# Expert tasks of a two-block model, cut into one step of 512 and three steps of 1024 hidden columns

## The edit

A task keeps its 42 units of 1 MB, its 504 weight matmuls and its 36 transposes, but not their order. It has one step of 512 columns (two gate and two up units, as before) and three of 1024, each with four gate units and four up units of two row chunks by 1024 columns. A down unit now holds, for each partition, two neighbouring rows of the weight, so that a partition's 8 KB lie together in memory; gate and up rows are read in runs of 4 KB instead of 2 KB. DVE writes the product in the order that fits the paired rows. A step of 1024 columns has two halves: two SiLUs, two products, two groups of four transposes and two splits, one behind the other on each engine. Gate sums lie in PSUM banks 2 and 3, up sums in 6 and 7, turned products in 0 and 1. The inner loops over steps are written out; one loop over the tasks is left. The two adds of earlier results per token half are moved behind the products of the last task's first two wide steps, and the computing of slot positions behind the first wide step.

```diff
+HALVES = 7
+WIDE = ((4, 8, 22), (14, 18, 34), (26, 30, 38))
...
-        moe_down_v = I["moe_w_down_2"][0].rearrange("e (k p) n -> p e k n", p=P)
+        moe_down_v = I["moe_w_down_2"][0].rearrange("e (b p r) n -> p e b (r n)", p=P, r=2)
...
-                    two(0, moe_gate_v, slice(0, WB), 7 * i)
-                    two(2, moe_up_v, slice(0, WB), 7 * i)
-                    with sp.Fori(1, 7) as j:
-                        n = 7 * i + j - 1
-                        two(4, moe_gate_v, bass.ds(j * WB, WB), n)
-                        two(6, moe_up_v, bass.ds(j * WB, WB), n)
-                        down(8, j * 4 - 4, n)
-                    down(4, 24, 7 * i + 6)
+                    for half in range(2):
+                        rows_of(half, moe_gate_v, 4 * half, 4, slice(0, WB))
+                    for half in range(2):
+                        rows_of(2 + half, moe_up_v, 4 * half, 4, slice(0, WB))
+                    for j, (gate_u, up_u, down_u) in enumerate(WIDE):
+                        cols = slice(WB + j * D, WB + (j + 1) * D)
+                        for q in range(4):
+                            rows_of(gate_u + q, moe_gate_v, 2 * q, 2, cols)
+                        for q in range(4):
+                            rows_of(up_u + q, moe_up_v, 2 * q, 2, cols)
+                        first = 0 if j == 0 else 4 * j - 2
+                        for q in range(first, 4 * j + 2):
+                            down(12 + q if j == 0 else WIDE[j - 1][2] + q - first, q)
+                    for q in range(4):
+                        down(38 + q, 10 + q)
...
+                def wide_step(i, j, start=False):
+
+                    gate_u, up_u, down_u = WIDE[j]
+                    for u in range(gate_u + 2, up_u + 2):
+                        split_hi(act, M0 + u, 7 * i)
+                    silu(i, 2 * j + 1, start)
+                    silu(i, 2 * j + 2, start)
+                    for h in (0,) if j == 0 else (2 * j - 1, 2 * j):
+                        product_hi(i, h)
+                    for u in range(up_u + 2, WIDE[j + 1][0] + 2 if j < 2 else down_u - 2):
+                        split_hi(act, M0 + u, 7 * i)
...
+                def product(i, h):
+
+                    dve.wait_ge(m_silu, HALVES * i + h + 1)
+                    if h == 0:
+                        dve.wait_ge(unit_used, used(M0 + 3, 7 * i))
+                    elif h % 2:
+                        dve.wait_ge(unit_used, used(M0 + WIDE[h // 2][1] + 3, 7 * i))
+                    nc.vector.tensor_tensor(m_act[:, h % 2, :].rearrange("p (b r q) -> p b q r", b=2, r=2),
+                                            m_sg[:, h % 2, :].rearrange("p (b q r) -> p b q r", b=2, r=2),
+                                            ps[UP_BANK[h]][:, :].rearrange("p (b q r) -> p b q r", b=2, r=2),
+                                            ALU.mult).then_inc(m_mult, 1)
...
+                def wide_step_lo(i, j, added=None):
+
+                    gate_u, up_u, down_u = WIDE[j]
+                    for u in range(gate_u + 2, up_u + 2):
+                        split_lo(dve, M0 + u, 7 * i)
+                    for h in (0,) if j == 0 else (2 * j - 1, 2 * j):
+                        product_lo(i, h)
+                    for u in range(up_u + 2, up_u + 6):
+                        split_lo(dve, M0 + u, 7 * i)
+                    product(i, 2 * j + 1)
+                    product(i, 2 * j + 2)
+                    if added:
+                        added()
+                    for u in range(up_u + 6, WIDE[j + 1][0] + 2 if j < 2 else down_u - 2):
+                        split_lo(dve, M0 + u, 7 * i)
...
-                step_lo(1)
-                step_lo(2)
+                first_step_lo(0, True)
+                wide_step_lo(0, 0)
                 positions()
...
+                wide_step_lo(n_last, 0, lambda: row_add(0, 0))
+                row_add(0, 1)
+                wide_step_lo(n_last, 1, lambda: row_add(1, 0))
+                row_add(1, 1)
...
+                def wide(u, banks, rounds):
+
+                    for q in range(4):
+                        pe.wait_ge(lo_done, RAW * rounds + (M0 + u + q + 1))
+                        slot = (M0 + u + q) % SPL
+                        for k in range(2):
+                            kc = 2 * q + k
+                            for half in range(2):
+                                cols = slice(k * D + half * WB, k * D + (half + 1) * WB)
+                                last = mm3(ps[banks[half]][:, :], a0_hi[:, kc, 0:P], a0_lo[:, kc, 0:P], w_hi[:, slot, cols],
+                                           w_lo[:, slot, cols], kc == 0, kc == DC - 1)
+                        last.then_inc(unit_used, 1)
...
                 def task(i, more):
...
+                    pe.wait_ge(m_silu, HALVES * i + 3)
+                    wide(14, (2, 3), 7 * i)
+                    turn_product(i, 1)
+                    turn_product(i, 2)
+                    wide(18, (6, 7), 7 * i)
+                    for q in range(4):
+                        down_block(i, 22 + q, 1 + q // 2, q % 2)
```

More of the change, by code:

```diff
@@ L549, in block_kernel @@
         y_back = [[region(TMP + t * D, D) for t in range(T)], [region(9216 + t * D, D) for t in range(T)]]
-        m_sg, m_act, m_y = region(4096, 512), region(4608, 512), region(5120, D)
+        m_sg, m_act, m_y = region(2560, 2, 512), region(4096, 2, 512), region(5120, D)
+        m_line = region(4096, 512)
         m_row = m_y
@@ L555, in block_kernel, with product_at @@
         z_count, z_in, z_scale = m_rt[:, 23, 0:T], m_rt[:, 23, T:2 * T], m_rt[:, 23, 2 * T:3 * T]
-        FIRST_BANKS = (6, 7, 0, 1)
+        FIRST_BANKS, TOKEN_BANKS = (6, 7, 0, 1), (3, 7)
         def first_tokens(c):
             return ps[FIRST_BANKS[c // 2]][:, (c % 2) * P:(c % 2 + 1) * P]
+        GATE_BANK, UP_BANK = (2, 2, 3, 2, 3, 2, 3), (6, 6, 7, 6, 7, 6, 7)
+        def product_at(buf, h):
+            if h == 0:
+                return buf[:, 0:4, P:S]
+            at = 4 * ((h - 1) % 2)
+            cols = slice(0, P) if (h - 1) // 2 % 2 == 0 else slice(P, S)
+            return buf[:, at:at + 4, cols]
         m_one = a0_hi[:, 0:T, P:S]
@@ L856, in task_loads, with rows_of, down @@
                 def task_loads(expert, i):
[L858 to L866, removed]
-                    two(0, moe_gate_v, slice(0, WB), 7 * i)
-                    two(2, moe_up_v, slice(0, WB), 7 * i)
-                    with sp.Fori(1, 7) as j:
-                        n = 7 * i + j - 1
-                        two(4, moe_gate_v, bass.ds(j * WB, WB), n)
-                        two(6, moe_up_v, bass.ds(j * WB, WB), n)
-                        down(8, j * 4 - 4, n)
-                    down(4, 24, 7 * i + 6)
+                    def rows_of(u, src, k0, n, cols):
+                        moe_load(u, src[:, expert, k0:k0 + n, cols].rearrange("p a k n -> p (a k) n"), 7 * i)
+                    def down(u, block):
+                        moe_load(u, moe_down_v[:, expert, block:block + 1, :].rearrange("p a k n -> p (a k) n"), 7 * i)
+                    for half in range(2):
[13 more added lines that the diff above has]
+                        down(38 + q, 10 + q)
                 task_loads(slice(0, 1), 0)
@@ L1320, in tokens_hi, with product_hi @@
                         act.wait_ge(m_gather, 2 * i + b + 3)
-                        nc.scalar.activation(a0_hi[:, 4 * b:4 * b + 4, 0:P], ps[6 + b][:, :].rearrange("p (c s) -> p c s", c=4),
+                        nc.scalar.activation(a0_hi[:, 4 * b:4 * b + 4, 0:P],
+                                             ps[TOKEN_BANKS[b]][:, :].rearrange("p (c s) -> p c s", c=4),
                                              ACT.Copy).then_inc(m_ahi, 1)
-                def product_hi(n, at=0):
-                    act.wait_ge(m_tr, n + 1)
-                    nc.scalar.activation(a1_hi[:, at:at + 4, 0:P], ps[0][:, :].rearrange("p (c s) -> p c s", c=4),
+                def product_hi(i, h):
+                    act.wait_ge(m_tr, HALVES * i + h + 1)
+                    nc.scalar.activation(product_at(a1_hi, h), ps[h % 2][:, :].rearrange("p (c s) -> p c s", c=4),
@@ L1328, in product_hi @@
                                          ACT.Copy).then_inc(m_phi, 1)
[L1330 to L1352, removed]
+                def silu(i, h, start=False):
+                    if h == 0:
+                        act.wait_ge(unit_used, used(M0 + 1, 7 * i))
+                    elif h % 2:
+                        act.wait_ge(unit_used, used(M0 + WIDE[h // 2][0] + 3, 7 * i))
+                    if not start or h > 1:
+                        act.wait_ge(m_mult, HALVES * i + h - 1)
+                    nc.scalar.activation(m_sg[:, h % 2, :], ps[GATE_BANK[h]][:, :], ACT.Silu).then_inc(m_silu, 1)
@@ new lines, in first_step @@
+                def first_step(i, start=False):
+                    if not start:
+                        split_hi(act, M0 + 2, 7 * i)
+                    split_hi(act, M0 + 3, 7 * i)
```

(192 more changed lines are left out.)

## What the kernel has to compute

```python
def swiglu(t, w_gate, w_up, w_down):
    return jnp.matmul(jax.nn.silu(jnp.matmul(t, w_gate)) * jnp.matmul(t, w_up), w_down)

def moe_swiglu(h, w_router, w_gate, w_up, w_down):
    b, l, d = h.shape
    t = h.reshape(b * l, d)
    logits = jnp.matmul(t, w_router).astype(jnp.float32)
    top_val, top_idx = lax.top_k(logits, TOP_K)
    gates = jax.nn.softmax(top_val, axis=-1)
    combine = jnp.sum(jax.nn.one_hot(top_idx, N_EXPERTS, dtype=jnp.float32) * gates[..., None], axis=1)
    out = jnp.zeros((b * l, d), jnp.float32)
    for e in range(N_EXPERTS):
        y_e = swiglu(t, w_gate[e], w_up[e], w_down[e]).astype(jnp.float32)
        out = out + combine[:, e:e + 1] * y_e
    return out.reshape(b, l, d).astype(h.dtype)
```

## Where the time went without the edit

| | |
|---|---|
| time, median of three runs (lowest to highest) | 1824.47 us (1824.45 to 1824.8) |
| profiled execution: span from first to last instruction | 1822.7 us (its own device time is one of those above or close to them; the page gives the span alone) |
| busy: PE, DVE, ACT | 1806.8, 1500.1, 1265.1 us |
| granted TensorE clock, mean | 0.999 of full speed |
| expert tasks (result writes of POOL, and the last one) | 7 + 1 |
| loads of the expert stage | 336 of 1 MB, median 6.9 to 7.3 us from issue to landing |
| DMA between 980 and 1095 us | 385 GB/s |

### One profiled run, no edit

One profiled execution on the slowest core, in us unless ns is written; L12 is line 12 of the kernel. 1 busy time (PEld: TensorE's weight loads), 2 busy tenths in 40 slices (PEclk: granted clock), 3 DMA queues, 4 the chain that ended last, 5 costly groups with the idle time before them and its releaser, 6 DMA issues.

```text
span 1822.7 us, 26908 instructions
## 1 busy us (share of the span) xinstructions
PE 1806.8 (99%) x9194; PEld 1532.2 (84%) x9194; DVE 1500.1 (82%) x1858; ACT 1265.1 (69%) x1660; POOL 138.3 (8%) x230
## 2 busy tenths in 40 slices
PE   9999999999999999999999999999999999999998
PEld 8888888888888899888888888888888888888886
DVE  6686787778666688586999999999999999999998
ACT  6645565556544666666878778787787777877876
POOL 2040050000000000140230000000000000000100
PEclk9999999999999999999999999999999999999999
DMA  9433568554555555515899999999999999999994
GB/s 338 153 95 138 177 189 338 196 196 139 188 194 174 171 176 185 185 38 171 334 377 397 406 367 384 391 351 411 376 370 390 360 404 371 368 405 362 384 412 183
DMA packets 239645, 512.49 MB, mean 281 GB/s; under 512 B 11036, under 2 KB 58490, under 8 KB 239498
## 3 DMA queue, kind: packets, MB, share of 16 engines
q1 hardware_dynamic: 235634, 493.08, 74.3%
q0 software_dynamic: 3808, 18.38, 2.5%
q10 hardware_dynamic: 144, 0.26, 0.0%
HBM read 505.38 MB, written 12.07 MB: 284 GB/s over the span
## 4 chain that ended last, share of the span: by engine, by line
PE 96%; DVE 2%; ACT 1%; issue 0%; POOL 0%; DVEq 0%; POOLq 0%; ACTq 0%
PE ps L262 25%; PE ps L264 25%; PE ps L263 25%; PE ps L2574 9%; PE ps L2577 4%; PE ps L2849 1%; PE ps L2369 1%; PE ps L2732 1%; DVE w_lo L255 0%; PE ps L2827 0%; PE ps L2292 0%; PE ps L2313 0%; PE ps L2689 0%; PE ps L2789 0%; PE ps L2246 0%
## 5 line engine op out<-in xcount | busy, mean ns | idle before, releaser
L255 DVE TENSOR_TENSOR w_lo<-raw,w_hi 128x1024 fp32r<-128x1024 f32 x937 | 1104.2, 1228 | 125.3 <-ACT w_hi L246 124.0
L246 ACT ACTIVATE w_hi<-raw 128x1024 fp32r<-128x1024 f32 x938 | 941.8, 1055 | 243.5 <-PE ps L264 230.6
L262 PE MATMUL ps<-w_hi,a 128*128 128x512 f32 (+1 forms) x1216 | 480.5, 395 | 0.8 <-DVE arena L1929 0.7
L264 PE MATMUL ps<-w_hi,a 128*128 128x512 f32 (+1 forms) x1216 | 472.7, 389 | 0.0
L263 PE MATMUL ps<-w_lo,a 128*128 128x512 f32 (+1 forms) x1216 | 471.7, 388 | 0.0
L262 PE MATMUL ps<-w_hi,a_hi 128*128 128x512 f32 (+1 forms) x720 | 280.6, 390 | 0.3 <-DVE a_lo L440 0.3
L264 PE MATMUL ps<-w_hi,a_lo 128*128 128x512 f32 (+1 forms) x720 | 278.7, 387 | 0.0
L263 PE MATMUL ps<-w_lo,a_hi 128*128 128x512 f32 (+1 forms) x720 | 278.6, 387 | 0.0
L264 PEld LDWEIGHTS ps<-w_hi,a 128*128 128x128 f32 x1216 | 228.2, 188 | 47.9
L262 PEld LDWEIGHTS ps<-w_hi,a 128*128 128x128 f32 x1216 | 228.5, 188 | 47.1 <-issue 1.7
L263 PEld LDWEIGHTS ps<-w_lo,a 128*128 128x128 f32 x1216 | 228.7, 188 | 44.3
(11 more groups left out here) (398 smaller groups left out, 1447.3 us busy)
## 6 DMA issues: line engine op xcount, KB each, us to landing
raw<-in_moe_w_gate_dram SPq DMA_DIRECT2D x112, 1024.0 KB, 6.9
raw<-in_moe_w_up_dram SPq DMA_DIRECT2D x112, 1024.0 KB, 7.3
raw<-in_moe_w_down_dram SPq DMA_DIRECT2D x112, 1024.0 KB, 7.1
raw<-in_ssd_w_in_dram SPq DMA_DIRECT2D x24, 1024.0 KB, 5.1
raw<-in_w_ffn_in_dram SPq DMA_DIRECT2D x22, 1024.0 KB, 5.1
raw<-in_w_in_dram SPq DMA_DIRECT2D x21, 1024.0 KB, 7.1
raw<-in_w_ffn_out_dram SPq DMA_DIRECT2D x11, 1024.0 KB, 4.9
raw<-in_dense_w_gate_dram SPq DMA_DIRECT2D x11, 1024.0 KB, 5.3
```

Source lines behind the costliest of these rows:

```text
L246: nc.scalar.activation(w_hi[:, u % SPL, part], raw[:, u % RAW, part], ACT.Copy).then_inc(hi_done, 1)
L255: last = nc.vector.tensor_tensor(w_lo[:, u % SPL, part], raw[:, u % RAW, part], w_hi[:, u % SPL, part].bitcast(F32), ALU.subtract)
L262: nc.tensor.matmul(o, lh, rh, start=start, stop=False, skip_group_check=True)
L264: return nc.tensor.matmul(o, ll, rh, start=False, stop=stop, skip_group_check=True)
```

## Timing with the edit

New time over old: 1.0019, so close to no change.

| | before | after |
|---|---|---|
| time, median of 11 runs each | 1824.8 us | 1827.96 us |
| span of the profiled execution | 1822.7 us | 1826.4 us |
| first expert task: first matmul to result write | 121.29 us | 122.87 us |
| six middle tasks: first to last result write | 710.91 us | 710.01 us |
| last task: result write to the scatter of its second half | 118.90 us | 121.36 us |

The ratio is 1.0019, with a 95% interval of 1.001 to 1.0028: about 3.2 us slower. The three stretches add up to +1.58 - 0.90 + 2.46 = +3.14 us. Each stretch is read from one profiled execution. The profiled spans differ by 3.7 us; 0.53 us of that lies before the expert stage, whose first matmul starts at 863.49 us before and at 864.02 us after. That start wanders: in the six profiled executions of this study it lies between 863.49 and 864.87 us, and no work ahead of it changed.

A forecast was written before the change was run, and what follows sets the result against it. The prediction took PE's own issue to bound the expert stage, gave longer loads nothing, and put the loss at 8 x 0.1 + 1, some 1.5 us, forecasting 1826 us with a range of 1822.5 to 1834 us.

The forecast's parts named there:

- PE sets the pace: Expert stage: PE's own matmuls and transposes take 118.3 us of a task's 118.48 us, and nothing else shows.
- longer runs in memory bring nothing: Expert-stage weight loads: they already land in time, so longer runs lie off the path and get no gain.
- the 0.2 us that the prediction had left beside PE's own work: Expert task: at most 0.2 us a task, under 2 us over eight, is anything but PE's own issue.
- the tasks lose 0.1 us each: Each of eight expert tasks: counted at 0.1 us lost; the end of a task may lose 0.2 us.
- the tightest unit keeps something in hand: Unit behind two SiLUs, two products and their splits: keeps about half a microsecond to spare.
- The product at 0.68 us, a pair at 1.36: DVE in the expert stage: one product takes 0.68 us, two in a row 1.36 us.
- the sum: Whole expert stage: expected loss of 8 x 0.1 + 1, given as some 1.5 us.
- a doubled product: DVE's reordered write doubles 0.68 us; three pairs a task each stall PE about 0.8 us: 1844 us; no separate chance.
- One microsecond for the position arithmetic and the result adds: First and last task: position arithmetic and two result adds on top of a pair cost 1 us for both.
- No measurable change: Whole kernel: 1826 us; chance 0.66 within 0.2%, 0.28 slower and 0.06 faster by over 0.2%.

## Afterwards

### Why the prediction was right, and which of its terms was mis-sized

The main cause of the loss is that DVE is away from the remainders for too long behind pairs of products in the first and the last task: the reordered write made each product 1108 ns long instead of 681, and in the last task result adds were laid behind two of the pairs. Where DVE has kept up, PE waits once DVE is away for more than about 2.2 us; a pair with an add kept it away for 3.22 us, and PE lost 1.03 us. The change takes 1827.96 us. With the plain write order alone the kernel took 1825.27 us, with the adds moved alone 1825.8 us, and with both 1824.56 us, as long as the kernel before (1824.65 us in the runs beside it). The change itself was measured against 1824.8 us, ratio 1.0019 (1.001 to 1.0028); in the traces that is +1.58 us in the first task, -0.90 us in six middle tasks and +2.46 us in the last.

- **That PE sets the pace and longer runs in memory bring nothing: right.** A middle task went from 118.48 to 118.34 us, by less than the 0.2 us that the prediction had left beside PE's own work. Eight transposes in a row cost 0.88 us instead of 0.90 in two groups, which explains part of the 0.14. Loads landed in 7.0 to 7.3 us, as before (6.9 to 7.3). With the down rows put back to 4 KB runs the six middle tasks took 710.00 us instead of 710.01, so the 8 KB runs are worth nothing there. The 4 KB runs of gate and up were not tried alone.
- **That the tasks lose 0.1 us each beside that: wrong in sign for the middle ones, and small.** The estimate that the tightest unit keeps something in hand held: a pair of products keeps DVE away for 1.88 us, under the 2.2.
- **The product at 0.68 us, a pair at 1.36: the term that was mis-sized most.** A product took 1108 ns and a pair kept DVE away for 1.88 us; the sum had nothing for a slower product. With the plain order alone a product took 680 ns again in the same steps, the first task went from 122.87 to 121.55 us, the last from 121.36 to 119.99, and the middle ones stayed: 2.7 us together. The prediction named a doubled product as its slow side and priced it at 0.8 us for each of 24 pairs, 1844 us. At 1.6 times its length the product did not stall PE once in the six middle tasks: that price was too high, since DVE had 2.2 us in hand.
- **One microsecond for the position arithmetic and the result adds: too small.** The two tasks that hold them lost 4.0 us, 1.58 and 2.46. With products in plain order, as the sum had them, 0.26 and 1.09 us were left, 1.35 us. With the four adds moved elsewhere and the long products kept, the last task went from 121.36 to 118.53 us, and the first kept its loss. The prediction had seen these pieces and their places, but not that they would meet a longer pair.

So in the last task the adds are the cause and the long product makes it worse: of the 2.8 us that the adds' place cost there, 1.4 went with the plain product alone, and all of it with the adds moved. In the first task the long product is the cause, beside remainders that were slow there, before the change too (9.98 us for eight halves, 9.16 in a middle task). The position arithmetic lies ahead of one of the three stops there; with the plain products PE lost only 0.04 us at that place. That the total came out near 1826 us is in part luck: a gain of 0.9 us that was not counted stood against a loss that was counted too small, and without that gain the change would have lost 4.0 us, 0.22%. "No measurable change" did not hold to the letter: the interval lies above 1, and as it reaches from 0.1% to 0.28%, it does not settle on which side of 0.2% the loss lies.

### What to carry to other kernels

Where an engine is the last one before the bottleneck, its share of busy time does not decide: look at the longest piece of other work between two of its deliveries, and compare it with the time in hand when a delivery falls due (here 2.2 us, and less where the deliveries themselves were slower). Pairing steps doubles that piece, so small work that was free behind a single step must be laid out anew. A layout that lengthens a load's runs brought nothing here, where PE did not wait for loads, and its price sat on another engine's write order.

### What the runs showed of the hardware that was not expected

A DVE product of 128x512 float32 values from PSUM and SBUF, written in an order that jumps 512 bytes forward after one value and 508 bytes back after the next, took 1108 ns against 681 ns in plain order, 0.83 ns more for each of the 512 values of a partition. The Trainium skill says of this in "SBUF — State Buffer", section "Specifications (TRN2)", that SBUF works in lines of 16 bytes and that each access crossing to a new line pays a penalty. The trace agrees in direction; no run here varied the stride or tried the short inner runs of the write apart from it.

After a stop of TensorE at the granted clock of full speed, the first matmul is followed by the next after 0.34 us instead of 0.23, so a stop cost 0.11 us beyond its length, at each of the three places of the last task (granted clock 1.00 in each).
